# x's column blocks turned from a copy in rounded-kind memory, in a two-layer encoder trunk

### Which function is being tuned?

```python
for l in range(DEPTH):                        # DEPTH = 2
    h = rms_norm(x, attn_norm[l])
    z = h @ w_in[l]
    ...                                       # latent attention and gated linear attention
    x = x + jnp.concatenate([a_out, g_out], axis=-1) @ w_out[l]
    h = rms_norm(x, ffn_norm[l])
    u = causal_dwconv(h @ w_up[l], conv_w[l], conv_b[l])
    gate, up = u[..., :D_FF], u[..., D_FF:]
    x = x + (jax.nn.silu(gate) * up) @ w_down[l]
```

### What was edited?

A second view of the tensor `a_split` (f32r, idle at the three seams) is named `x_words`, with room for all of x. At the three seams POOL waits for each finished block and copies it by DMA from `xk` to `x_words`, bit for bit, 512 KB a block, twelve in all. `turn_x` then waits for the copy and transposes from `x_words` with `unit`, a copy of the identity that DVE rounds once near the start; the transposes are f32r. The four turns at the very start stay as they were. Each of the twelve turns stands half a chunk to a chunk later on PE: behind chunks 49, 51 and 53, behind the MLP's first chunk, behind down chunks 1, 2 and 3, and at the end of layer 1's first chunk. On DVE `x_sum` now stands ahead of `x_low` of q = 3, and between the layers `x_low(q-1)` stands behind the add of block q.

```diff
+        unit = sb("unit", [P, P], F32R)
+        x_words = a_split[:, :, :].rearrange("p a b -> p (a b)").rearrange("p (b c) -> p b c", b=TT)
...
+                for which in ((1, 0) if l + 1 < DEPTH else (1,)):
+                    for q in range(4):
+                        cols = slice(512 * q, 512 * q + 512)
+                        wait_x(pool, l + 1 - which, which, q)
+                        pool.dma_start(x_words[:, :, cols].bitcast(F32), xk[:, :, cols]).then_inc(x_moved[q], 16)
...
                     if g == 0 and s == 0:
+                        x_sum(l, 1)
                         x_low(l, 1, 3)
-                        x_sum(l, 1)
...
-                    if last and l + 1 < DEPTH and q >= 1:
-                        x_low(l + 1, 0, q - 1)
                     cols = slice(512 * q, 512 * q + 512)
...
+                    if last and l + 1 < DEPTH and q >= 1:
+                        x_low(l + 1, 0, q - 1)
...
+            dve.tensor_copy(unit[:, :], ident).then_inc(unit_rounded, 1)
...
             def turn_x(l, which, q):
-                wait_x(pe, l, which, q)
+                if which == 0 and l == 0:
+                    wait_x(pe, l, which, q)
+                else:
+                    pe.wait_ge(x_moved[q], 16 * (2 * l + which))
...
-                            mm = pe.transpose(banks[:, n, j * T + b * P:j * T + (b + 1) * P], xk[:, b, tile * P:(tile + 1) * P], ident)
+                            to = banks[:, n, j * T + b * P:j * T + (b + 1) * P]
+                            cols = slice(tile * P, (tile + 1) * P)
+                            if which == 0 and l == 0:
+                                mm = pe.transpose(to, xk[:, b, cols], ident)
+                            else:
+                                mm = pe.transpose(to.bitcast(F32R), x_words[:, b, cols], unit[:, :])
...
-                        if g == 0 and s == 0 and a == 3:
-                            turn_x(l, 1, 3)
...
+                    if g == 0 and s == 0:
+                        turn_x(l, 1, 3)
...
-                            if g + 1 == NG and l + 1 < DEPTH and q >= 1:
-                                turn_x(l + 1, 0, q - 1)
                     mm.then_inc(slot_free, 1)
+                    if g + 1 == NG and l + 1 < DEPTH and q >= 1:
+                        turn_x(l + 1, 0, q - 1)
...
-                        first_chunk(l, q, {1: 3} if q == 0 else {})
+                        first_chunk(l, q, {3: 3} if q == 0 else {})
...
-                    if k in (48, 50, 52):
-                        turn_x(l, 1, (k - 48) // 2)
+                    if k in (49, 51, 53):
+                        turn_x(l, 1, (k - 49) // 2)
```

More of the change, by code:

```diff
@@ L238, in trunk_program @@
         x_landed = [semaphore(f"x_landed{q}") for q in range(4)]
+        x_moved = [semaphore(f"x_moved{q}") for q in range(4)]
+        unit_rounded = semaphore("unit_rounded")
         zeroed = semaphore("zeroed")
@@ L1826, in _ @@
                     out_chunk(k)
-                    if k in (48, 50, 52):
-                        turn_x(l, 1, (k - 48) // 2)
+                    if l == 0 and k == 46:
+                        pe.wait_ge(unit_rounded, 1)
+                    if k in (49, 51, 53):
+                        turn_x(l, 1, (k - 49) // 2)
                 mlp_order(l, up, down)
```

### What did one profiled run look like?

One profiled execution on the slowest core, in us unless ns is written; L12 is line 12 of the kernel. 1 busy time (PEld: TensorE's weight loads), 2 busy tenths in 40 slices (PEclk: granted clock), 3 DMA queues, 4 the chain that ended last, 5 costly groups with the idle time before them and its releaser, 6 DMA issues.

```text
span 2131.5 us, 26621 instructions
## 1 busy us (share of the span) xinstructions
PE 2126.7 (100%) x11116; PEld 1822.6 (86%) x11116; DVE 1530.9 (72%) x1846; ACT 999.5 (47%) x1093; POOL 17.8 (1%) x22
## 2 busy tenths in 40 slices
PE   9999999999999999999999999999999999999999
PEld 8888788888888888888888887888888888888887
DVE  6666666877777777777756657678777777777776
ACT  6764545434444434434456645454434444344442
POOL 0000000000000000000001000000000000000000
PEclk9999999999999999999999999999999999999999
DMA  8554455556555555555564544555556555555553
GB/s 265 170 187 132 165 178 174 183 198 197 193 183 183 192 197 198 180 192 184 198 186 141 184 152 158 178 178 197 187 187 199 186 190 197 184 192 195 181 198 139
DMA packets 293996, 391.97 MB, mean 184 GB/s; under 512 B 11072, under 2 KB 200564, under 8 KB 293876
## 3 DMA queue, kind: packets, MB, share of 16 engines
q1 hardware_dynamic: 293316, 389.72, 55.4%
q0 software_dynamic: 384, 0.27, 0.1%
q10 hardware_dynamic: 176, 0.27, 0.0%
HBM read 388.14 MB, written 2.10 MB: 183 GB/s over the span
## 4 chain that ended last, share of the span: by engine, by line
PE 100%; ACT 0%; DVE 0%; issue 0%; ACTq 0%
PE X L1470 15%; PE G L1470 15%; PE G L1383 12%; PE G L1385 12%; PE G L1384 12%; PE X L1477 8%; PE G L1477 8%; PE X L1385 4%; PE X L1384 4%; PE X L1383 4%; PE G L1421 1%; PE X L1452 1%; PE X L1707 0%; PE X L1764 0%; PE X L1775 0%; PE X L1733 0%
## 5 line engine op out<-in xcount | busy, mean ns | idle before, releaser
L877 DVE TENSOR_TENSOR lo<-raw,hi 128x2048 fp32r<-128x2048 f32 (+2 forms) x371 | 839.1, 2262 | 285.7 <-ACT hi L552 279.5
L552 ACT ACTIVATE hi<-raw 128x2048 fp32r<-128x2048 f32 (+2 forms) x371 | 702.2, 1893 | 614.8 <-PE G L1385 317.2
L1470 PE MATMUL G<-hx,hi 128*128 128x512 f32 x1408 | 336.2, 391 | 0.0
L1470 PE MATMUL X<-hx,hi 128*128 128x512 f32 x1408 | 335.9, 391 | 0.0
L1470 PEld LDWEIGHTS G<-hx,hi 128*128 128x128 f32 x1408 | 260.0, 188 | 51.1
L1470 PEld LDWEIGHTS X<-hx,hi 128*128 128x128 f32 x1408 | 258.8, 188 | 50.0
L1383 PE MATMUL G<-hi,hx 128*128 128x512 f32 (+1 forms) x480 | 187.1, 390 | 0.0
L1477 PEld LDWEIGHTS X<-hx,lo 128*128 128x128 f32 x1408 | 180.5, 191 | 6.9
L1477 PEld LDWEIGHTS G<-hx,lo 128*128 128x128 f32 x1408 | 180.5, 191 | 6.9
L1385 PE MATMUL G<-lo,hx 128*128 128x512 f32 (+1 forms) x480 | 182.7, 381 | 0.0
L1477 PE MATMUL X<-hx,lo 128*128 128x256 f32 x1408 | 182.6, 283 | 0.0
(11 more groups left out here) (269 smaller groups left out, 2248.0 us busy)
## 6 DMA issues: line engine op xcount, KB each, us to landing
raw<-in_w_up SPq DMA_DIRECT2D x176, 1024.0 KB, 5.1
raw<-in_w_down SPq DMA_DIRECT2D x88, 1024.0 KB, 5.0
raw<-in_w_in SPq DMA_DIRECT2D x55, 1024.0 KB, 5.2
raw<-in_w_out SPq DMA_DIRECT2D x32, 1024.0 KB, 5.0
raw<-in_w_uq SPq DMA_DIRECT2D x8, 768.0 KB, 4.5
raw<-in_w_in SPq DMA_DIRECT2D x8, 640.0 KB, 4.1
raw<-in_w_ukv SPq DMA_DIRECT2D x4, 1024.0 KB, 5.8
xk<-in_x SPq DMA_DIRECT2D x4, 512.0 KB, 8.0
```

Of the source, the lines that this page charges most:

```text
L552: act.activation(hi[:, k % SLOTS, 0:n], raw[:, k % SLOTS, 0:n], ACT.Copy).then_inc(hi_ready, 1)
L877: dve.tensor_tensor(lo[:, s, 0:n], raw[:, s, 0:n], hi[:, s, 0:n].bitcast(F32), ALU.subtract).then_inc(lo_ready, 1)
L1470: pe.matmul(bank2(un)[:, i, :], w_hi[:, at:at + P], hx[:, tile, :], start=tile == 0, stop=False)
```

### How long did it take before?

| | us |
|---|---|
| median of 3 runs (lowest to highest) | 2133.21 (2132.92 to 2133.48) |
| span of the profiled execution | 2131.5 |
| PE busy | 2126.7 |
| PEld busy | 1822.6 |
| DVE busy | 1530.9 |
| ACT busy | 999.5 |
| POOL busy | 17.8 |

### What did the forecast say?

PE was taken to bound the kernel, busy 2126.7 of 2131.5 us. MLP seams 7.4 plus between layers 1.1 minus saving 3.9 gave +4.6: span 2136.1, median 2137.8 us, range 2134.0 to 2145.5.

### Did it help?

New time over old: 1.0025, so close to no change.

The changed kernel takes 2139.03 us, the median of 12 runs (2137.79 to 2140.96), beside 2133.49 us for the kernel before (12 runs, 2132.92 to 2134.58). The ratio is 1.0025, with a 95% interval of 1.0017 to 1.0033.

A forecast was written before the change was run, and what follows sets the result against it.

The forecast's parts named there:

- The saving of a turn: Twelve moved turns on PE: f32r transposes paced at 0.066 us save 0.32 us a turn, 3.9 us in all.
- rival 2: PE's turns: weight loads pace f32r transposes at 0.11 us, so no saving and 2140.1 us; chance 0.18.
- When block 3 is finished: Seams into the MLP: DVE's add, behind block 2's `x_low`, ends 4.4 us after chunk 53, before 1.5.
- How long a copy takes when alone: POOL's 512 KB copy: 4.6 us from block finished to copy landed, ends 3.3 and 6.9 us.
- rival 1: POOL's copies land in 3.3 us, so the result is not slower, 2134.2 us; chance 0.22.
- the wait for block 3: Both seams into the MLP: PE idles 3.0 us ahead of block 3's turn until its copy lands.
- The copy between the layers: Seam between the layers: the same 4.6 us from block finished to copy landed; waits there sum to 1.1 us.
- turn 0: Between the layers: block 0's copy lands at 5.5 us, PE is there at 5.44, wait 0.1 us.
- The factors: Both seams into the MLP: PE waits 0.7 us ahead of the two spreading matmuls for reciprocal and product.
- Turn 2 and chunk 2 between the layers: Between the layers: PE waits 0.7 us at block 2's turn and 0.25 us for layer 1's chunk 2.
- What was to be hidden was: Copies of blocks 0 to 2 into the MLP, POOL's layer 1 gate loads and the rounded identity cost nothing.

The follow-up runs named there:

- the run of paces: Changed kernel plus 96 extra PE instructions, f32 and f32r transposes and plain f32r matmuls of several widths, ahead of layer 0's first MLP turn; span 2144.0 us.
- The two experiments on order: Changed kernel with block 2's turn moved back behind chunk 52 (ratio 1.0021); changed kernel with DVE's adds ahead of `x_low` at the MLP seams (1.0006).

### Why was the prediction right, and where two errors met?

The forecast was a span of 2136.1 us, and 2136.1 was measured. The median came 1.2 us above the forecast, since the runs of the changed kernel lie 2.9 us above its profile and not 1.7. The place and the kind of every wait were forecast; several sizes were not, and their errors nearly cancel.

- **The saving of a turn: the term was twice too large.** The step was the pace of 0.066 us for an f32r transpose. The turn's starts in the changed kernel and the run of paces give 0.085, and by the shift of the starts a turn saves 0.16 and not 0.32; the kernel with unrounded transposes from the copy confirms it with 1.9 us for all. The step took f32r for paced by columns, because the 88-column f32 transposes seemed to hide their load. They do pass at 0.075, but that didn't carry over to f32r. (Two paces were read from quotients; by starts the f32r matmuls with two columns come every 0.112 us, read as 0.106, and the narrow f32 transposes every 0.075, read as 0.078.) The truth lay between the two ends given (0.066 and 0.11); rival 2 had the right kind of limit, one that the columns don't set, with too large a size (0.11).
- **When block 3 is finished: right.** Forecast 4.4 us after chunk 53, measured 4.22 (from 337.69 to 340.63 + 1.28 = 341.91). The two experiments on order show that the reason was the right one, too: `x_low` behind the moved turn, ahead of the add.
- **How long a copy takes when alone: mis-sized.** Forecast 4.6 us from "finished", measured 3.5 (0.3 to wake, 3.2 from issue to landing). I had started from POOL's 32 KB load at 3.0 us, and that load itself was beside a weight load; it was not a row of an empty queue. The Trainium skill (DMA: Bandwidth & Descriptors, Anatomy of one DMA) gives an estimate of 3.2 us for 512 KB, and the copy agrees where it runs alone: 3.13 to 3.23. So rival 1 was right on the size of this term and the wait for block 3 was 1.5 and not 3.0.
- **The copy between the layers: mis-sized the other way.** The same 4.6 us were taken there, and turn 0 was to cost 0.1. Block 0 was finished at the time that was forecast, POOL issued 0.3 us later, and the copy took 5.55 us. The wait was 1.43. The forecast charged 0.3 to 0.4 us for a weight load in flight. That was too little, and it left out the instruction packet that stands there in every profile. Block 1's copy, at the same distance from its load but without such a packet, took 4.3 us in the changed kernel, so by an estimate some 1.2 of the 5.55 go with the packet. The rows below are DVE's and POOL's timelines there, and all copies issued from 1050 to 1076 us in the changed kernel:

```profile
1054.84 0.69 DVE L1021 TENSOR_TENSOR xk<-G,xk 128x512 f32<-128x512 f32 x1 [0.54 <-PE G L1396]
...
1055.83 0.72 POOL L548 DMA_DIRECT2D a_split<-xk  x1 [712.90 <-DVE xk L1021]
...
a_split<-xk POOLq DMA_DIRECT2D x4, 512.0 KB, 4.8
```

- **The factors: right.** 0.62 and 0.61 us against 0.7, with the chain that was forecast: `x_high`, ACT's split, DVE's split, product. The kernel with the factors first shows that it is order alone.
- **Turn 2 and chunk 2 between the layers**: 0.33 and 0.27 against 0.7 and 0.25.
- **What was to be hidden was**: the copies of blocks 0 to 2 in the seams, POOL's late loads for layer 1 and the rounded identity: PE has no wait that ends with any of them.

So a saving that was 2.0 us too large and waits that were 2.1 us too large gave the right sum: that the number is exact is luck, that the order of the waits is right is not. One duration for the copy, 4.6 us, stood for two cases, 3.5 and 5.9 from "finished", and a forecast with both cases and the true pace would have been just as right for better reasons. The start's share (0.15 us here, up to 1.0 elsewhere) and the 2.9 us from span to median were in no step; why the runs of the changed kernel spread more widely (3.2 us from the fastest to the slowest, 1.7 for before) stays open. Not tried: a turn that reads `xk` in the rounded kind without any copy, which would ask for the adds to write that kind.

### What carries over to other kernels?

When work on a busy engine is made cheaper by a detour over a copy, first find the operations that stand in program order between "data ready" and "copy issued": here the order of one add and one `x_low` on DVE, an engine that is idle over a quarter of the time, decided over 3.1 us, more than all twelve cheaper turns were worth. Cost a copy twice, alone and beside the transfers that are in flight when it starts (the profile's instruction queue among them: 3.2 and 5.5 us here), and use the detour only at the seams where even the longer one hides. Before a slow transfer is put down to its neighbour, look at the same place in a kernel without that neighbour. And don't carry a pace over from one form of matmul to another: ask first for a row that shows which limit holds for that form.

### What did the runs show of the hardware?

- An f32r transpose has a pace of 0.084 to 0.087 us whether 128, 88 or 32 columns move; a plain f32r matmul of 128 columns has 0.112, an f32 transpose 0.109 with 128 columns and 0.075 with 88. That narrow f32 transposes beat narrow f32r ones was not expected by any theory here.
- A copy of 512 KB within SBUF lands 3.1 to 3.2 us after its issue when alone, by POOL's queue or SP's; the first packet on POOL's queue is seen after 1.3 us. In the changed kernel, copies issued 1.5 to 2.1 us behind a 1 MB load have their first packet after 2.0 to 2.7 us and land after 4.3 to 5.55; those issued 2.7 us behind one have it after 1.4 us and land after 3.6 to 4.2.
- A packet of 16 KB on the instruction queue, 0.9 to 1.0 us long, stands beside block 0's copy between the layers. The weight load there takes 6.4 us with the copy and 6.6 without any copy, for 5.1 at most places.
- POOL is busy for 0.72 to 0.80 us with the issue of such a copy, and starts it 0.3 us after the operation that it waited for; SP issues 0.03 us after it.
